# A two-layer decoder step on eight cores: transposes moved to DMA, gate product to VectorE, output projection behind the gate halves

## The diff under test

Three convolution buffers XC in place of two (the third shares memory with the pooling buffers EXT). The gate product h * silu(gate) moves from GpSimd to VectorE, and the keeping of the last h from VectorE to ScalarE, one step later. Blocks 4 to 31 are transposed into UT by a DMA transpose issued on SyncE's queue, from the single buffer XS; the gain of the norm is multiplied into W_in instead, by VectorE and, for the first quarter, by ScalarE and GpSimd. In the first layer the output projection moves behind both gate halves of the input projection, between the two gate pairs. The history taps of the convolution run every second step for two pairs. ScalarE gets a one-element Silu before the tanhs, scheduled by hand, and the squares write to other scratch tiles.

```
-        EXT = [sb("EXT%d" % i, [128, 31 + T], F32) for i in range(2)]
+        EXTP = sb("EXTP", [128, 2, 31 + T], F32)
+        EXT = [EXTP[:, i, :] for i in range(2)]
-        XC, A2M, TR, SG, TI = [pair(0), pair(1)], pair(3), ...
+        XC, A2M, TR, SG, TI = [pair(0), pair(1), EXTP[:, :, 31:]], pair(3), ...
...
 # TensorE, step t
                 inproj(t, 0, 0)
                 inproj(t, 1, 0)
-                if t == 0:
-                    transposes(4)
-                sample(t)
-                if t >= LAG:
-                    out(t - LAG)
-                inproj(t, 0, 1)
                 if t < NP:
+                    inproj(t, 0, 1)
                     lru_gates(t, 0)
                     inproj(t, 1, 1)
+                    if t >= LAG:
+                        out(t - LAG)
                     lru_gates(t, 1)
                 else:
+                    sample(t)
+                    out(t - LAG)
+                    inproj(t, 0, 1)
                     inproj(t, 1, 1)
                     grouped(t)
-                for b in blocks(t)[-1:]:
-                    transposes(b)
...
 # ScalarE
             def conv_tap(t, ci):
-                if t >= 2 and ci == 0:
-                    e.wait_ge(pool_hg, t - 1)
-                    e.wait_ge(dve_hst, t - 1)
+                if t >= 3 and ci == 0:
+                    e.wait_ge(dve_hg0, t - 2)
+                    e.wait_ge(act_hst, t - 2)
...
+            def keep_h(t):
+                j = t % 4
+                e.wait_ge(dve_scan, 2 * t + 2)
+                e.activation(out=HSTp[:, 2 * j:2 * j + 2, :], in_=XC[t % 3][:, :, T - 1:T], func=AF.Copy).then_inc(act_hst, 1)
+            def silu_set(t):
+                e.wait_ge(act_set, t)
+                e.activation(out=SETC[:, 0:1], in_=NEGH[:, 0:1], func=AF.Silu).then_inc(act_set, 1)
...
                     conv_tap(t, 1)
+                    if t > 1:
+                        keep_h(t - 2)
                     if t:
                         multiplier(t - 1)
+                        silu_set(t)
...
 # VectorE
+            def gain(l, j, half):
+                c0, c1 = half * D + j * 512, half * D + j * 512 + 512
+                if l == 0 and j == 0:
+                    c0 += 256
+                e.wait_ge(ld_win[l][2 * j + half], 16)
+                for k in range(NCH):
+                    w = W_in[l][:, k, c0:c1]
+                    last = e.tensor_scalar(out=w, in0=w, scalar1=vcol(k, V_BNORM if l else V_ANORM), scalar2=0.0,
+                                           op0=ALU.mult, op1=ALU.add)
+                last.then_inc(dve_w, 1)
...
                     conv(t, 0)
+                    conv(t, 1)
                     if t == 0:
-                        ut(4)
-                    conv(t, 1)
+                        gain(0, 0, 0)
+                        gain(0, 0, 1)
...
                 if t >= LAG:
                     residual(t - LAG)
...
                     bterm(t - 1)
                     scan(t - 1)
-                for b in blocks(t)[-1:]:
-                    ut(b)
-                if 0 < t <= NP:
-                    keep_h(t - 1)
+                    gate_h(t - 1)
+                if t == 1:
+                    gain(0, 1, 0)
+                    gain(0, 1, 1)
+                elif t in (6, 7):
+                    gain(1, 0, t - 6)
+                elif t in (NP, NP + 1):
+                    gain(1, 1, t - NP)
...
 # SyncE's queue
+            def transpose(b):
+                e.wait_ge(pool_xs, b - 3)
+                if b >= 8:
+                    e.wait_ge(pe_g, 8 * (b // 4) - 8)
+                s = b % 4
+                e.dma_start_transpose(out=UT[(b // 4) % 2][:, :, s * 128:(s + 1) * 128], in_=XS[:, :]).then_inc(ld_ut, 16)
...
 # GpSimd: scale(b) waits for the transpose of the block before; gate_h and every second history_taps go
+                if b > 4:
+                    e.wait_ge(ld_ut, 16 * (b - 4))
```

More of the change, by code:

```diff
@@ L102, in build_program @@
         NEGH = sb("NEGH", [128, 1], F32)
+        SETC = sb("SETC", [128, 1], F32)
         ST = sb("ST", [128, NCH, 19], F32)
@@ L115, in pair @@
             return WK[:, 1024 * i:1024 * i + 1024].rearrange("p (c t) -> p c t", t=T)
-        XC, A2M, TR, SG, TI = [pair(0), pair(1)], pair(3), [pair(4), pair(2)], [pair(5), pair(6)], pair(7)
+        XC, A2M, TR, SG, TI = [pair(0), pair(1), EXTP[:, :, 31:]], pair(3), [pair(4), pair(2)], [pair(5), pair(6)], pair(7)
         WIN = WK[:, 7168:7695]
-        IOTI, HCT = TMP16[:, 0, :].bitcast(I32), TMP16[:, :, 0:2]
+        IOTI, HCT = TMP16[:, 0, :].bitcast(I32), TMP16[:, 1, 0:8].rearrange("p (c t) -> p c t", t=2)
         ZS = TR[0]
@@ L129, in build_program, with junk @@
         VROWS = WK[0:16, 0:1024]
+        def junk(b):
+            if b < 4:
+                return XS0[b]
+            if b < 21:
+                return FN[:, 0:512].bitcast(BF16)
+            if b < 24:
+                return WK[:, 7695:8207].bitcast(BF16)
+            return A2M[:, 0, :].bitcast(BF16)
         W0F = [ub[:, :, :].rearrange("p c t -> p (c t)").bitcast(F32).rearrange("p (k n) -> p k n", n=256) for ub in (UT[1], HG[1])]
-        XSR = WK[0:TS, 0:1024]
-        E0 = WK[:, 1024:2048].rearrange("p (c t) -> p c t", t=128)
+        XSR = WK[0:TS, 1024:2048]
+        E0 = WK[:, 0:1024].rearrange("p (c t) -> p c t", t=128)
         RAW0 = WK[0:TS, 2048:3072]
@@ L182, in build_program @@
         ld_w0 = [sem("ld_w0_%d" % h) for h in range(2)]
+        ld_ut = sem("ld_ut")
         st_old = sem("st_old")
@@ L203, in build_program @@
         act_ea = sem("act_ea")
+        act_hst = sem("act_hst")
+        act_set = sem("act_set")
         act_ln = sem("act_ln")
@@ L217, in build_program @@
         dve_ut = sem("dve_ut")
+        dve_w = sem("dve_w")
         dve_conv = sem("dve_conv")
@@ L227, in build_program @@
         dve_pl = sem("dve_pl")
+        dve_hg0 = sem("dve_hg0")
         dve_hg = sem("dve_hg")
@@ L249, in outs_before @@
             return min(max(t - LAG, 0), NB)
-        def trs_before(t):
-            return min(t + 5, NB) if t else 4
         def blocks(t):
             return (4, 5) if t == 0 else (t + 5,) if t + 5 < NB else ()
[L259 to L263, removed]
         def pe(e):
             def transposes(b):
[L268 to L274, removed]
+                e.wait_ge(dve_xs, b + 1)
                 for k in range(NCH):
-                    last = e.transpose(out=dst[:, k * 128:(k + 1) * 128], in_=src[:, k * 128:(k + 1) * 128], identity=IDENTB[:, :])
+                    last = e.transpose(out=PT0[b][:, k * 128:(k + 1) * 128], in_=XS0[b][:, k * 128:(k + 1) * 128], identity=IDENTB[:, :])
                 last.then_inc(pe_tr, 1)
@@ L285, in inproj @@
                     e.wait_ge(pool_w, half + 1)
[L286 to L289, removed]
+                elif t in (1, 2, NP, NP + 2) and ci == 0:
+                    e.wait_ge(dve_w, {1: 1, 2: 3, NP: 5, NP + 2: 7}[t] + half)
                 if t % 4 == 0 and ci == 0 and half == 0:
-                    e.wait_ge(dve_ut, t + 4)
+                    if t:
+                        e.wait_ge(ld_ut, 16 * t)
+                    else:
+                        e.wait_ge(dve_ut, 4)
                 if t and half:
@@ L309, in lru_gates @@
                 if n == 0:
-                    e.wait_ge(pool_w, 4)
+                    e.wait_ge(pool_w, 3)
+                    e.wait_ge(act_w, 3)
                     e.wait_ge(dve_ut, 4)
@@ L446, in sample @@
                     e.wait_ge(pool_ho, 2 * NP)
-                    e.wait_ge(dve_hst, NP)
+                    e.wait_ge(act_hst, NP)
                     e.wait_ge(dve_res, 29)
@@ L456, in out @@
                 if o % 4 == 0:
-                    e.wait_ge(dve_hg if l else pool_hg, o % NP + 4)
+                    e.wait_ge(dve_hg if l else dve_hg0, o % NP + 4)
                 if bank is PO:
-                    e.wait_ge(dve_ut, trs_before(o + LAG))
                     if o:
@@ L514, in square @@
                     e.wait_ge(ld_xn[b % 2], 16 * (b // 2 - 1))
-                    e.wait_ge(pe_tr, b)
-                e.activation(out=junk, in_=src[:, :], func=AF.Square, accum_out=SS[:, b % 4:b % 4 + 1]).then_inc(act_sq, 1)
+                    if b > 4:
+                        e.wait_ge(act_sq, b)
+                    if b == 21:
+                        e.wait_ge(dve_v, NP)
+                    elif b == 24:
+                        e.wait_ge(pe_s, 1)
+                    elif b > 27:
+                        e.wait_ge(act_fsq, b - 27)
+                e.activation(out=junk(b), in_=src[:, :], func=AF.Square, accum_out=SS[:, b % 4:b % 4 + 1]).then_inc(act_sq, 1)
             def rstd(b):
@@ L539, in silu @@
                 if 2 <= t < NP + 2:
-                    e.wait_ge(pool_hg, t - 1)
+                    e.wait_ge(dve_hg0, t - 1)
                 elif t >= NP + 2:
@@ L573, in ext_in @@
                     e.wait_ge(pool_ho, n - 1)
+                else:
```

(102 more changed lines are left out.)

8 lines of the change are left out of this document (1 added, 7 removed).

## The computation

```
def recurrent_layer(x, ...):                      # layer 0
    u = rmsnorm(x, g)
    xb, gate = split(u @ w_in, 2)                 # 1024 -> 2048
    xc = causal_conv(xb, conv_buf, conv_w, conv_b)          # 4 taps
    r, ig = sigmoid(blockdiag(xc, w_r) + b_r), sigmoid(blockdiag(xc, w_i) + b_i)
    a = exp(-8 * r * softplus(-lam))
    h_t = a_t * h_{t-1} + sqrt(1 - a_t**2) * ig * xc        # scan over tokens
    return x + (h * silu(gate)) @ w_out
def pool_layer(x, ...):                           # layer 1
    xb, gate = split(rmsnorm(x, g) @ w_in, 2)
    z = (grouped(mean over windows 2, 4, 8, 16 of xb - xb) + b_grp) * scale
    return x + (z * silu(gate)) @ w_out
```

## Where the time went without the edit

| | |
|---|---|
| time, median of 3 runs | 515.93 us (514.05 to 516.9) |
| profiled execution | 513.47 us, span of its slowest core 511.9 us |
| TensorE (PE) busy | 424.9 us, 83% |
| VectorE (DVE) busy | 395.1 us, 77% |
| ScalarE (ACT) busy | 306.0 us, 60% |
| GpSimd (POOL) busy | 257.0 us, 50% |

### Profiler output for the unedited kernel

One profiled execution on the slowest core, in us unless ns is written; L12 is line 12 of the kernel. 1 busy time (PEld: TensorE's weight loads), 2 busy tenths in 40 slices (PEclk: granted clock), 3 DMA queues, 4 the chain that ended last, 5 costly groups with the idle time before them and its releaser, 6 DMA issues.

```text
span 511.9 us, 8332 instructions; the slowest of 8 cores (506.5 to 511.9 us)
## 1 busy us (share of the span) xinstructions
PE 424.9 (83%) x2312; PEld 198.8 (39%) x2312; DVE 395.1 (77%) x501; ACT 306.0 (60%) x442; POOL 257.0 (50%) x315
## 2 busy tenths in 40 slices
PE   2667477898887896878888999979979999999991
PEld 1233133343333343333444455434435455444440
DVE  2737959999999999999979756876875775787565
ACT  5369689989988987886865332324644542443322
POOL 0456758867677758666667502333430641232131
PEclk9978788899999998989989989999989999999996
DMA  7999999978952233321325432722213322322185
GB/s 237 247 180 218 187 208 169 176 153 124 223 185 97 88 126 124 124 92 73 120 87 146 143 124 78 230 100 83 83 43 123 105 83 83 104 83 83 42 277 202
DMA packets 30868, 69.77 MB, mean 136 GB/s; under 512 B 2435, under 2 KB 15747, under 8 KB 30806
## 3 DMA queue, kind: packets, MB, share of 16 engines
q1 hardware_dynamic: 19350, 57.17, 33.6%
q0 software_dynamic: 11472, 12.06, 17.1%
HBM read 63.64 MB, written 18.36 MB: 160 GB/s over the span
## 4 chain that ended last, share of the span: by engine, by line
PE 42%; DVE 21%; issue 13%; DMA 11%; POOL 7%; ACT 5%; DVEq 1%; SPq 1%; POOLq 0%; ACTq 0%
PE PG L303 13%; PE PO L470 10%; PE PA L303 8%; DMA W_in<-a_w_in 7%; DVE WK L733 6%; DMA HG<-a_w_in 3%; PE PR L328 3%; DVE WK L759 3%; DVE ST L766 2%; PE PO L276 2%; DVE WK L797 2%; POOL HG L1083 2%; PE PG L380 2%; DVE WK L723 2%; ACT L552 2%
## 5 line engine op out<-in xcount | busy, mean ns | idle before, releaser
L303 PE MATMUL PG<-UT,W_in 128*128 128x512 bf16 x512 | 127.3, 400 | 13.4 <-DMA W_in<-a_w_in 7.0
L303 PE MATMUL PA<-UT,W_in 128*128 128x512 bf16 x512 | 121.7, 393 | 1.6 <-DVE UT L717 1.6
L470 PE MATMUL PO<-W_out,HG 128*128 128x512 bf16 x464 | 104.9, 379 | 4.3 <-POOL HG L1083 3.9
L543 ACT ACTIVATE WK<-PG 128x1024 f32<-128x1024 f32 x32 | 32.8, 1024 | 96.1 <-PE PG L303 90.6
L303 PEld LDWEIGHTS PG<-UT,W_in 128*128 128x128 bf16 x512 | 51.8, 102 | 82.4 <-issue 29.5
L733 DVE SCALAR_TENSOR_TENSOR WK<-PA,VT,WK 128x511 f32<-128x511 f32 (+2 forms) x96 | 71.7, 747 | 12.6 <-ACT WK L534 5.5
L303 PEld LDWEIGHTS PA<-UT,W_in 128*128 128x128 bf16 x512 | 50.5, 101 | 60.1 <-issue 9.5
L1115 POOL COPY ST<-EXT 128x15 f32<-128x15 f32 x32 | 11.4, 360 | 111.9 <-ACT EXT L574 111.9
L470 PEld LDWEIGHTS PO<-W_out,HG 128*128 128x128 bf16 x464 | 44.4, 98 | 58.4 <-issue 7.9
L717 DVE TENSOR_TENSOR UT<-PO,VT 128x1024 bf16<-128x1024 bf16 x30 | 36.5, 1216 | 37.1 <-PE PO L276 36.9
L759 DVE TENSOR_TENSOR_SCAN WK<-WK,ST 128x512 f32<-128x512 f32 x32 | 43.4, 1398 | 3.6 <-DVE WK L749 3.6
(11 more groups left out here) (174 smaller groups left out, 655.6 us busy)
## 6 DMA issues: line engine op xcount, KB each, us to landing
XR<-x_p SPq DMA_DIRECT2D x34, 512.0 KB, 4.8
XN<-x_p SPq DMA_DIRECT2D x30, 512.0 KB, 4.2
x_p<-XR SPq DMA_DIRECT2D x16, 512.0 KB, 3.0
y_p<-XR SPq DMA_DIRECT2D x16, 512.0 KB, 2.9
W_in<-b_w_in POOLq DMA_DIRECT2D x4, 1024.0 KB, 17.9
W_in<-a_w_in POOLq DMA_DIRECT2D x2, 1024.0 KB, 29.3
W_out<-a_w_out POOLq DMA_DIRECT2D x2, 1024.0 KB, 36.3
W_out<-b_w_out POOLq DMA_DIRECT2D x2, 1024.0 KB, 15.0
```

The lines of the kernel that those rows point to most:

```text
L303: last = e.matmul((PG if half else PA)[:, ci, :], lhsT=W_in[l][:, k, m * 128:(m + 1) * 128], rhs=ut[:, k, :], start=(k == 0), stop=(k == N ...
L470: last = e.matmul(bank[:, half, :], lhsT=hg[:, k, s * 128:(s + 1) * 128], rhs=W_out[l][:, k, half * 512:(half + 1) * 512], start=(k == 0), ...
L543: e.activation(out=SG[t % 2], in_=PG[:, :, :], func=AF.Silu).then_inc(act_sil, 1)
```

## Expected

It took VectorE to bound the first layer's projection steps, a ring through TensorE's projection to bind them after the change, and TensorE to bind the second layer: 516 + 35 - 7 - 3 = 541 us, range 520 to 557.

## Measured

Change in run time: +14.6%.

The changed kernel takes 590.71 us (median of 4 runs, 589.95 to 591.33), the kernel before 515.21 us beside it: the ratio is 1.146, with an interval from 1.142 to 1.150. It is slower by 75.5 us. The profiled execution spans 588.8 us.

The account below looks back on a forecast made before the run.

Parts of the forecast that it names:

- the ring: First-layer steps with a projection: cast, second gate half, projection, then VectorE's residual, products, scans and next taps, 16.25 us.
- 17.2 us were forecast for a step: First-layer steps with a projection: 16.25 us, plus about 1 us for gate pair, two short copies and hand-overs.
- the forecast 35 for eleven: First layer: eleven steps with an output projection lose 3.2 us each, +35 us together.
- steps of 14.0 us: Kernel before, first layer: the ten steps between 100 and 240 us, bound by VectorE, take 14.0 us each.
- The DMA transposes have nearly a step to land and should be hidden: DMA transposes into UT: nearly a step to land, so no waiting expected; no time of their own in the sum.
- the steps before the first projection even with before: First-layer steps without projection: gain about 1 us each, eaten up by the weight scaling on VectorE at the start.
- A term of -3: Last term of the sum to 541: 3 us taken off, with no working given.
- Seven us gained in the second layer: Second layer, bound by TensorE: 11 blocks lose their transposes, 0.61 us each, -7 us.
- steps of about 13 us without the ring: First layer: VectorE's busy time falls to about 12.5 us, so a step goes down to ScalarE's some 13 us.

## Afterwards

### Why the prediction was right in its direction and too low in its size

**The main cause is the output projection's new place on TensorE: 71.8 of the 75.5 us lost.** The first gate pair (the two matmuls of the recurrence's gates) needs VectorE's convolution taps, cast by GpSimd; behind it come the second gate half of the input projection (8 matmuls) and then, after the change, the output projection. The prediction said that in this place the projection closes a ring with VectorE, which runs the projection's residual (the addition that takes its result) ahead of the step's products, scans and the next taps. That held: with only the projection put back ahead of the gate halves the kernel took 518.9 us in place of 590.7, and VectorE's ten waits for the projection, 63.3 us from step 5 to 15, were gone. With TensorE's order left and only the residual moved behind the gate product the time was 540.2 us, and these waits 5.0 us. The forecast came from the order of the instructions and not from how busy the engines are: VectorE's busy time fell by 9 us while the kernel lost 75.

**The step that failed is the ring's size: 17.2 us were forecast for a step, 21.1 were measured.** Over ten steps that is 64.5 us lost in place of the forecast 35 for eleven. The forecast also set the ring against steps of 14.0 us, a window of 140 us divided by its ten steps; dated by ScalarE's large Silu, one in each step, the steps of the kernel before took 14.7, so by its own ring it should have put the loss at 28 us. It took each part of the ring from the trace of the kernel before, where VectorE hardly waited (its largest wait from step 5 to 15 adds up to 2.7 us). Two parts are longer inside the ring:
- The second gate half was put at 1.89 us and took 3.39. TensorE had waited 7.7 us ahead of the gate pair; the granted clock was 0.52 in the stretch of pair and half, mostly the level of 1.2 GHz, and 1.00, that of 2.4 GHz, in the projection behind them (0.82 on the mean of 180 to 300 us). With the wait filled by 28 matmuls a step the mean was 0.99, the half took 1.89 us, and the kernel 573.9 us: 16.8 us of the loss were the clock. The Trainium skill ("TensorE: Matmul & The Clock Gate", "HAM oscillation — how this bites in real kernels") says that a wait inside a repeated loop can throttle TensorE again in every pass; the trace agrees, with the second gate half at 3.08 to 3.62 us in all eleven steps that carry a projection.
- The gate product was put at 1.22 us and took 2.53. In every step of the ring it meets GpSimd's square of the decay (224.78 to 227.24 us in the step shown), and ends 1.1 us behind the end of that. With the projection back in place its median is 1.22 us. The Trainium skill ("SBUF — State Buffer", "Who interferes with whom") says that a VectorE instruction with two inputs in SBUF contends with a GpSimd instruction that reads SBUF; the trace agrees.
- The rest is small: the norm's gains multiplied into the second layer's weights in two steps, 2.18 us each in the ring, and hand-overs. Of the 3.9 us a step that were missing, the clock is 1.7, the gate product 1.3 and the gains 0.4 on the mean; the last 0.5 wasn't traced.

**"The DMA transposes have nearly a step to land and should be hidden" was wrong at the start.** In the steady state they land in 3.1 us, and nothing waits for them. But the first two share the DMA engines with the weights (84.7% of them), landed after about 20 us, and held GpSimd twice for 18 us, for XS, the source of the transposes, is a single buffer and GpSimd's casts queue behind its filling in order. The forecast had the steps before the first projection even with before; they lost 20.0 us. With the first four DMA transposes back on TensorE and the projection ahead, the kernel took 509.5 us in place of 518.9 with the projection alone. The profile of the kernel before had shown the busy DMA engines in the first slices; the forecast gave the landing no time of its own there. The Trainium skill ("Advanced Engine Details and Errata", "X-Bar Transpose (TRN2)") has transposes as fast as regular DMAs; beside the weights the trace doesn't agree: transposes of 256 KB took 19.6 and 21.4 us, plain loads of 512 KB issued just ahead of the first 11.0 and 13.6. What makes the transpose the slower one there wasn't tried.

**The rest of the forecast's sum.** Of the 50 us between the forecast 541 and the measured 590.7, the ring is 29.5 and the start 20. A term of -3 in the sum (516 + 35 - 7 - 3) came without a working, and no run shows it.

**Seven us gained in the second layer: the number was right, in part by luck.** Steps 15 to 31 took 219.2 in place of 226.1 us. The forecast put that down to the transposes that TensorE no longer does. From the Silu of step 16 to that of step 31 the time fell from 209.7 to 202.2 us, but TensorE's busy time only from 197.8 to 193.8: about 4 of these 7.5 us. No run took the transposes alone.

**Why the freed VectorE time brought nothing in the first layer.** The forecast was steps of about 13 us without the ring. With the projection ahead, the three steps behind the gains do take 12.7 to 13.1 us, against 13.5 to 14.8 in the kernel before. But the two steps that hold a gain take 18.2 and 16.4 us, and a gain 3.82 us where GpSimd works beside it; no run left the gains out, so their price is read from these steps and not shown by a run. From step 5 to 15 it is 146.6 us, as before (146.8). What is left of the whole change, once the ring and the early transposes are out, is 509.5 us, 0.988 times the kernel before (0.984 to 0.992), some 6 us.

### What to carry to other kernels

Before an instruction is moved within an in-order engine, follow its result to the engine that needs it, and from there through that engine's program back to the moved instruction: if the way closes within a step, a step takes at least its length, however idle the engines are. Where the engine that needs it has other work that doesn't, putting that first opens the ring; here that gave back 50.5 of the 75.5 us, until a second ring set the step. Sum such a ring with the prices that hold inside it: matmuls after a wait at the lower clock, instructions that now meet another engine's, and transfers at the landing time of their own stretch of the run.

### What the runs showed of the hardware that wasn't expected

- Matmuls whose results nobody reads, 280 of them, made the kernel 16.8 us faster, since with them in the wait the granted clock was 0.99 in place of 0.82 on the mean of 180 to 300 us.
- A VectorE product of 128x1024 takes 1.22 us alone and 2.53 us when GpSimd's product of 2.08 to 2.46 us began first. With the projection put back, one took 1.23 us though GpSimd's began 0.25 us behind it (246.19 and 246.44 us), and one 2.94 us where GpSimd's began 0.03 us ahead (277.11 and 277.14). The keeping of h, 128x2 elements, took 1.55 us on the mean before; in one step of that trace it ended with GpSimd's gate product, at 200.90 and 200.87 us.
- A DMA transpose of 128x1024 bf16 adds many small packets: packets under 512 bytes rose from 2,435 to 32,003 with 28 transposes, 1,056 each. Beside the weights a transpose landed in 19.6 and 21.4 us, where plain loads of twice its bytes took 11.0 and 13.6 (8.0 to 13.3 in the run without early transposes); whether the small packets make the difference wasn't tried.
